# Wide products for the meta tokens, early weights and a second bank for the last ranking, in a hybrid decoder block

## The chip, the cores and the metric

The kernel runs on one core of one Trainium2 chip. Its time is device microseconds of one execution; before the change it is 4983.81 us, the median of three runs (4973.58 to 4983.83).

## What is computed

One decoder block on 1024 tokens of width 1024, in float32, with 16 meta tokens ahead of them. Two mixers read the same input: a gated linear recurrence (HGRN2, 8 heads) and a latent attention (16 heads). Their outputs are gated, added and projected, and the sum with the input is normalised. Then a PEER layer follows: per token and head, two scores against 128 sub-keys each, the 16 best of each, the 16 best of the 256 sums, and those 128 experts (8 heads by 16) are fetched, a row of `peer_u` and a row of `peer_v` each. Cut to what matters here:

```python
f = lower_bound + (1 - lower_bound) * sigmoid(h @ w_f)      # also of the 16 meta tokens
i = h @ w_i                                                 # also of the 16 meta tokens
state = f[..., None] * state + einsum(1 - f, i)             # recurrence over meta, then real tokens
...
h = layer_norm(ALPHA * h + mixed)
q = (h @ w_query).reshape(T, 8, 2, 128)
s = einsum('thpd,hpnd->thpn', q, sub_keys)
s_top, i_top = top_k(s, 16)
best, sel = top_k(s_top[0] + s_top[1], 16)                  # gives experts and gates
a = einsum('tkd,td->tk', u_table[experts], h)
out = einsum('tk,tkd->td', gelu(a) * gates, v_table[experts])
```

## The kernel before

The tokens go in four parts of 256 (`PARTS`, two blocks `NB` of 128 each), and each part goes through five stages: `hgrn`, `latent`, `attend`, `mix`, `norm`. A stage ends at `end_stage`: TensorE (PE), ScalarE (ACT), VectorE (DVE) and SyncE (SP) wait for one another. The ranking of a part (which experts each token takes) runs beside the `hgrn` stage of the next part; the last part has no next one, so its ranking stands alone at lines 860 to 875.

The experts' rows run as a second stream beside all of this, one step `q` for each of the 1024 (block, expert slot) pairs. GpSimd (POOL), line 1579, issues in strict order, for each step, one indirect DMA of 128 rows of `u` (512 KB, slot `q % 6`, two steps ahead) and one of `v` for a token 136 steps behind (`LAG`). A `u` transfer waits until VectorE has used its slot (semaphore `udot`, `u_dot`, line 1087), a `v` transfer until TensorE has (`vdone`, `v_token`, line 449). On PE, ACT and DVE a generator holds these steps, and `until(goal(part, stage, x))` advances it to a step number that is written down for each point of the main work (`QUOTA`, 48 steps for the last ranking). So in the last ranking each engine does 6 steps per head, and after it 220 steps with a `u` and a `v` transfer and 136 with a `v` transfer alone remain, whatever the time is.

The start (lines 495 to 516): for each of the 8 recurrence heads, TensorE takes 8 k-tiles of `wF` as the stationary operand with 16 meta tokens moving, then the meta tokens as the stationary operand with 128 columns of `wI` moving. There is one buffer for each weight, so SyncE (line 351) loads the next only when a product is done. Then come the sigmoid on ScalarE, six operations on VectorE (lines 1180 to 1192), eight transposes (line 505), a copy, eight small products and the copy of the state `S_all` (line 1194); only then `project` F, G, I, Q of part 0's first head (line 684) and the transpose of its keys (line 578). SyncE loads the tokens `XT` and these four weights after the last meta product (line 373).

The last ranking: SyncE (lines 360 to 367) loads a head's query weights `wpq` (2 x 512 KB, one buffer) when the head before has done its query products, and its sub-keys. TensorE makes the queries (32 matmuls of 256 columns) into PSUM bank 2, ScalarE copies them to `qT`, TensorE makes the scores into the same bank, ScalarE copies them to `SS`; the next queries must wait for that copy (`pse`). VectorE ranks (`rank`, line 1195), waiting for `pse` at the head of each round, with the gates of the head before (line 1209) in front. TensorE's order is queries, scores, then 6 steps of the expert stream, then the next queries. The indices of the `v` rows are turned at line 541 and copied at line 1290 once the ranking is done. The page prints most matmuls under line 441 (`mm`) and most ScalarE work under 826 (`run`). A float32 k-tile counts as two matmuls in the profile.

Of the kernel before, what the change touches and what calls it, by code (L numbers as in the profile page):

```python
# [21 lines left out]
P = 128  # L22
# [94 lines left out]
def build_program(nc, a):  # L117

    with ExitStack() as ctx:
# [61 lines left out]
        def at(off):  # L181
            top[0] = off
# [13 lines left out]
        at(0)  # L196
        UR = [new(D) for _ in range(NU)]
# [94 lines left out]

        def jobs_of(part, m):
# [51 lines left out]
        def _(sp):  # L345
            sp.dma_start(C[:], a["consts"]).then_inc(sem["c_in"], 16)
            sp.dma_start(y1, a["cross"]).then_inc(sem["c_in"], 16)
            sp.dma_start(PV[:], a["pvec"]).then_inc(sem["c_in"], 16)
            sp.dma_start(XM[:], a["xm"]).then_inc(sem["c_in"], 16)
            for h in range(HG):  # L350
                sp.wait_ge(sem["m_F"], h)
                sp.dma_start(wF, a["whg"][h, 0]).then_inc(sem["wF_in"], 16)
                sp.wait_ge(sem["m_I"], h)
                sp.dma_start(wI, a["whg"][h, 3]).then_inc(sem["wI_in"], 16)
            sp.wait_ge(sem["m_F"], HG)
            sp.wait_ge(sem["m_I"], HG)
# [12 lines left out]
            for part in range(PARTS):  # L369
# [69 lines left out]
        def _(pe):  # L439
# [63 lines left out]
            pe.wait_ge(sem["m_dve"], 6)  # L503
            for h in range(HG):
                last = pe.transpose(PS[0:META, 1536 + P * h:1536 + P * h + P], mks[:, META * h:META * h + META],
                                    ident)
            last.then_inc(sem["m_pe"], 1)
            pe.wait_ge(sem["m_act"], 3)
# [1157 lines left out]
```

## Time and profile before

| | |
|---|---|
| median of three runs | 4983.81 us |
| the profiled execution | 4984.61 us, its span 4982.8 us |
| TensorE busy | 4192.9 us, 84% |
| VectorE busy | 2543.0 us, 51% |
| GpSimd busy | 2255.6 us, 45% |
| ScalarE busy | 664.9 us, 13% |
| mean granted TensorE clock | 0.894 |
| DMA | 1367.5 MB, mean 274 GB/s |

The profile is one execution; its times are in microseconds from the span's start. 1.8 us of the execution's time lie outside the span. The granted clock is in parts of 2.4 GHz, so 0.50 is 1.2 GHz. A count in brackets is of instructions.

### The profile page before, as it was taken

The numbers are of one execution on the slowest core, as the hardware profiler recorded it, in microseconds if no ns is written. First come the engines' busy times: TensorE is split into PE (matmuls) and PEld (weight loads), VectorE is DVE, ScalarE is ACT, GpSimd is POOL, SyncE is SP. The second block draws the span as 40 slices with busy tenths as digits, with TensorE's granted clock in tenths as the row PEclk, the third lists the DMA queues.
The fourth block names the chain that finished last, engine by engine and source line by source line (L and its number), as shares of the span: only waits on it lengthen the run. The fifth ranks groups of instructions, "written<-read, shape, count | busy, mean of one in ns | idle before, by whom it ended". The sixth has DMA issues, their size and how long they took to land.

```text
span 4982.8 us, 51998 instructions
## 1 busy us (share of the span) xinstructions
PE 4192.9 (84%) x19476; PEld 2578.4 (52%) x19476; DVE 2543.0 (51%) x6173; ACT 664.9 (13%) x1420; POOL 2255.6 (45%) x2052
## 2 busy tenths in 40 slices
PE   8998998878889888899889888899989755666666
PEld 7876867755456576545456576555557431000000
DVE  2522028877533588645533588655543386444420
ACT  0212011112100121111210111122210010000000
POOL 0000001145755323567665323466665445777765
PEclk8989998899989998989999999999999876666689
DMA  4311444468999766889899766788899777999998
GB/s 147 115 43 47 141 157 150 133 223 277 342 350 379 286 221 233 292 302 337 304 349 378 296 219 223 274 310 315 298 328 356 291 246 272 402 409 406 407 374 346
DMA packets 371337, 1367.54 MB, mean 274 GB/s; under 512 B 41360, under 2 KB 45712, under 8 KB 364176
## 3 DMA queue, kind: packets, MB, share of 16 engines
q0 software_dynamic: 294912, 1073.87, 58.9%
q1 hardware_dynamic: 75024, 286.15, 16.1%
q10 hardware_dynamic: 1152, 4.19, 0.2%
q8 instruction: 157, 2.57, 0.2%
q14 instruction: 92, 0.75, 0.0%
HBM read 1359.85 MB, written 4.19 MB: 274 GB/s over the span
## 4 chain that ended last, share of the span: by engine, by line
PE 50%; DVE 16%; POOL 14%; DMA 11%; issue 7%; ACT 2%; DVEq 0%; PEldq 0%; PEld 0%; SPq 0%; ACTq 0%; POOLq 0%
PE PS L441 49%; DMA ARENA<-in_v,ARENA 9%; POOL ARENA L1599 7%; POOL ARENA L1589 7%; DVE ARENA L1091 3%; ACT ARENA L826 1%; PE PS L733 1%; DVE ARENA L1386 1%; DMA ARENA<-in_wout 1%; DVE ARENA L1271 1%; DVE ARENA L1276 1%; DVE ARENA L1330 1%; DVE ARENA L1263 1%; DVE ARENA L1235 1%; DVE ARENA L1489 1%
## 5 line engine op out<-in xcount | busy, mean ns | idle before, releaser
L441 PE MATMUL PS<-ARENA 128*128 128x256 f32 (+7 forms) x15184 | 3429.3, 462 | 698.2 <-DMA ARENA<-in_v,ARENA 448.0
L441 PEld LDWEIGHTS PS<-ARENA 128*128 128x128 f32 (+3 forms) x15184 | 2043.9, 176 | 1947.7 <-DMA ARENA<-in_v,ARENA 1002.4
L1589 POOL DMA_INDIRECT ARENA<-in_u,ARENA x1024 | 1164.8, 1137 | 2259.8 <-DVE ARENA L1091 1206.5
L1091 DVE CUSTOM_DVE_ANT_0 ARENA<-ARENA 128x1024 f32<-128x1024 f32 x1024 | 1224.5, 1219 | 334.2 <-DMA ARENA<-in_u,ARENA 333.1
L1599 POOL DMA_INDIRECT ARENA<-in_v,ARENA x1024 | 1090.6, 1065 | 449.1 <-issue 248.0
L826 ACT ACTIVATE ARENA<-PS 128x256 f32<-128x256 f32 (+6 forms) x608 | 261.2, 442 | 2645.3 <-PE PS L441 2642.1
L1489 DVE TENSOR_REDUCE ARENA<-PS 128x1 f32<-128x144 f32 (+7 forms) x128 | 99.2, 775 | 628.2 <-PE PS L441 628.0
L441 PE MATMUL PS<-ARENA,ckvn 128*128 128x128 f32 (+1 forms) x1536 | 202.4, 280 | 9.8 <-ACT ARENA L986 9.2
L441 PE MATMUL PS<-krT,ARENA 64*128 64x512 f32 (+3 forms) x448 | 195.1, 516 | 0.0
L441 PE MATMUL PS<-ckvn,ARENA 128*128 128x512 f32 (+2 forms) x512 | 179.9, 472 | 7.0 <-ACT ARENA L826 5.9
L441 PEld LDWEIGHTS PS<-ARENA,ckvn 128*128 128x128 f32 (+1 forms) x1536 | 172.1, 178 | 21.5 <-ACT ARENA L986 11.5
L826 ACT ACTIVATE ARENA<-PS,ARENA 128x144 f32<-128x144 f32 (+7 forms) x128 | 96.5, 754 | 639.9 <-DVE ARENA L1491 639.9
L1518 DVE TENSOR_TENSOR ARENA<-PS,ARENA 128x256 f32<-128x256 f32 x32 | 13.6, 425 | 272.6 <-PE PS L441 272.6
L1370 DVE SCALAR_TENSOR_TENSOR ARENA<-ARENA,PS 128x128 f32<-128x128 f32 x192 | 66.6, 347 | 155.4 <-PE PS L441 155.0
L826 ACT ACT_TABLE_LOAD x106 | 136.0, 1283 | 73.3 <-PE PS L441 70.3
L1522 DVE TENSOR_TENSOR ARENA<-PS,ARENA 128x256 f32<-128x256 f32 x32 | 13.6, 425 | 227.8 <-PE PS L441 227.8
L441 PEld LDWEIGHTS PS<-krT,ARENA 64*128 64x128 f32 x448 | 67.7, 189 | 113.9 <-issue 108.7
L733 PEld LDWEIGHTS PS<-C,ARENA 128*128 128x128 f32 (+1 forms) x704 | 78.1, 136 | 88.1 <-issue 76.1
L733 PE MATMUL PS<-C,ARENA 128*128 128x128 f32 (+1 forms) x704 | 119.3, 286 | 0.0
L441 PEld LDWEIGHTS PS<-ckvn,ARENA 128*128 128x128 f32 x512 | 83.2, 192 | 53.0 <-issue 33.0
L1113 DVE BATCH_NORM_STATS2 ARENA<-ARENA 128x6 f32<-128x512 f32 x16 | 10.3, 684 | 190.6 <-ACT ARENA L826 190.6
L1473 DVE COPY ARENA<-PS 128x512 f32<-128x512 f32 (+3 forms) x96 | 49.1, 511 | 87.6 <-PE PS L733 87.3
(147 smaller groups left out, 1914.3 us busy)
## 6 DMA issues: line engine op xcount, KB each, us to landing
ARENA<-in_whg SPq DMA_DIRECT2D x144, 512.0 KB, 4.7
ARENA<-in_wmix SPq DMA_DIRECT2D x96, 512.0 KB, 6.6
ARENA<-in_wmix SPq DMA_DIRECT2D x32, 1024.0 KB, 5.6
ARENA<-in_wpq SPq DMA_DIRECT2D x64, 512.0 KB, 4.9
ARENA<-in_wh SPq DMA_DIRECT2D x64, 448.0 KB, 5.2
ARENA<-in_u,ARENA POOLq DMA_INDIRECT x1024, 6.6
ARENA<-in_v,ARENA POOLq DMA_INDIRECT x1024, 6.6
ARENA<-in_wc SPq DMA_DIRECT2D x28, 512.0 KB, 7.9
```

What stands on the lines that cost most here:

```text
L441: return pe.matmul(out, lhsT, rhs, start=start, stop=stop, skip_group_check=True)
L733: last = pe.transpose(wide(bk)[0:r, cols(s)], PR[n % 2][:, P * t:P * t + r], ident)
L826: return act.activation(out, in_, func, **kw).then_inc(sem[done], 1)
L1091: dve.tensor_tensor_reduce(UR[slot], UR[slot], HB2[B // NB % 2][:, B % NB, :], 1.0, 0.0, ALU.mult, ALU.add, GA[B % 2][:, k:k + 1]).then_in ...
L1235: yield from wave(lambda s: dve.max_index(tI(s)[:, 8:16], tV(s)[:, 8:16], S(s)), 2 * NB, 5, "dv", B1)
L1263: tt(OH.rearrange("p (n r) -> p n r", r=TOP), bsf.rearrange("p b j z -> p (b j z)").unsqueeze(2).to_broadcast([P, NB * TOP * 2, TOP]), C[: ...
L1271: last = tt(oh[:, b], oh[:, b], tif[:, b].unsqueeze(1).to_broadcast([P, TOP, 2, TOP]), ALU.mult)
L1276: dve.tensor_reduce(osum.rearrange("p b j z -> p (b j z)"), OH.rearrange("p (n r) -> p n r", r=TOP), AX, ALU.add).then_inc(sem["dvc"], 1)
L1370: stt(Spp[(p + 1) % 2] if p < NPAIR - 1 else S_all[:, h, :], Spp[p % 2] if p else S_all[:, h, :], Dp[:, p:p + 1], bank(3 if p % 2 == 0 els ...
L1489: dve.reduce_max(smx[:, i:i + 1], PS[:, 0:nk], AX).then_inc(sem["mx"], 1)
L1589: pool.indirect_dma_start(UR[n % NU], None, a["u"], bass.IndirectOffsetOnAxis(ap=EIDX2[part % 2][:, B % NB, k:k + 1], axis=0)).then_inc(go ...
L1599: pool.indirect_dma_start(VR[T % NV], None, a["v"], bass.IndirectOffsetOnAxis(ap=VIDX2[part % 2][:, B % NB, t:t + 1], axis=0)).then_inc(go ...
```

## The change

The forget and input weights of the meta tokens come as four 2 MB arrays (`wm`, each 512 columns wide) into the buffers `WM`, which lie where the expert rows lie later. SyncE issues all four, the constants, `XT` and the first head's weights without waiting. TensorE makes four products with the 16 meta tokens stationary and 512 columns moving. The forget logits then stand as 16 rows, so ScalarE copies them to `mksT` and eight small products with an identity turn them. The rest of the meta work (`meta_state`: the transposes, the small products and the wait for `S_all`) moves behind `project` F and G of the first head. VectorE's sigmoid wait and its PSUM source follow (`m_act` 3, columns from 1024).

In the last ranking the query weights of heads 0 and 1 are loaded in the last `norm` stage, into `XT` and `YH`; those of heads 2 to 5 right after its end, all at once; those of 6 and 7 after the query products of heads 0 and 1. The sub-keys of six heads come in one transfer. Even and odd heads use PSUM banks 2 and 3, and TensorE makes the queries of head h + 1 right after the scores of head h, ahead of the 6 steps. Semaphore counts shift where a semaphore is shared (`wga_in` and its like by 16, `ln_in` by 16, `m_act` by 2).

```diff
+        at(0)
+        WM = [new3(KD, 512) for _ in range(4)]
...
+        LAST = PH * (PARTS - 1)
+        at(scratch - MH * TOK)
+        free = [new3(KD, P) for _ in range(8)]
+        keys_free = new(6 * 2 * P).rearrange("p (h j k) -> p h j k", h=6, j=2)
...
+        def query_weights(H, j):
+            h = H - LAST
+            if h < 0 or h == 6:
+                return wpq[j]
+            return whole(XT, j) if h in (0, 7) else whole(YH, j) if h == 1 else free[2 * (h - 2) + j]
...
+        def rank_bank(H):
+            return 2 + H % 2 if H >= LAST else 2
...
+            sp.dma_start(XM[:], a["xm"]).then_inc(sem["ln_in"], 16)
+            for z in range(2):
+                sp.dma_start(WM[z], a["wm"][0, z]).then_inc(sem[("wga_in", "wgb_in")[z]], 16)
             sp.dma_start(C[:], a["consts"]).then_inc(sem["c_in"], 16)
             sp.dma_start(y1, a["cross"]).then_inc(sem["c_in"], 16)
             sp.dma_start(PV[:], a["pvec"]).then_inc(sem["c_in"], 16)
-            sp.dma_start(XM[:], a["xm"]).then_inc(sem["c_in"], 16)
-            for h in range(HG):
-                sp.wait_ge(sem["m_F"], h)
-                sp.dma_start(wF, a["whg"][h, 0]).then_inc(sem["wF_in"], 16)
-                sp.wait_ge(sem["m_I"], h)
-                sp.dma_start(wI, a["whg"][h, 3]).then_inc(sem["wI_in"], 16)
-            sp.wait_ge(sem["m_F"], HG)
-            sp.wait_ge(sem["m_I"], HG)
+            for z in range(2):
+                sp.dma_start(WM[2 + z], a["wm"][1, z]).then_inc(sem[("wa_in", "wb_in")[z]], 16)
...
+                if part == PARTS - 1:
+                    for h in range(2):
+                        for j in range(2):
+                            sp.dma_start(query_weights(LAST + h, j), a["wpq"][h, j]).then_inc(sem["wpq_in"], 16)
+                    sp.wait_ge(sem["wo"], 2 * NB * PARTS)
+                    sp.dma_start(keys_free, a["wsk"][0:6].rearrange("h p j k -> p h j k")).then_inc(sem["wsk_in"], 16)
                 end_stage(sp, 5 * part + 4)
-            for H in range(PH * (PARTS - 1), PH * PARTS):
-                ranking(H)
-                sub_keys(H)
+            sp.wait_ge(sem["wpq_in"], 32 * LAST + 64)
+            for h in range(2, 6):
+                for j in range(2):
+                    sp.dma_start(query_weights(LAST + h, j), a["wpq"][h, j]).then_inc(sem["wpq_in"], 16)
+            sp.wait_ge(sem["wpq_in"], 32 * LAST + 192)
+            sp.wait_ge(sem["wsk_in"], 16 * LAST + 16)
+            for h in range(6, 8):
+                sp.wait_ge(sem["pq"], LAST + h - 6)
...
-            pe.wait_ge(sem["c_in"], 64)
-            for h in range(HG):
-                pe.wait_ge(sem["wF_in"], 16 * h + 16)
-                product(PS[:, h * META:h * META + META], lambda kt: wF[:, kt, :], lambda kt: XM[:, kt, :]
-                        ).then_inc(sem["m_F"], 1)
-                pe.wait_ge(sem["wI_in"], 16 * h + 16)
-                product(PS[0:META, h * P + 512:h * P + 512 + P], lambda kt: XM[:, kt, :], lambda kt: wI[:, kt, :]
-                        ).then_inc(sem["m_I"], 1)
...
+            pe.wait_ge(sem["ln_in"], 16)
+            for z in range(2):
+                pe.wait_ge(sem[("wga_in", "wgb_in")[z]], 16)
+                product(PS[0:META, 512 * z:512 * z + 512], lambda kt: XM[:, kt, :], lambda kt: WM[z][:, kt, :]
                         ).then_inc(sem["m_F"], 1)
+            pe.wait_ge(sem["wa_in"], 16)
+            product(PS[0:META, 1024:1536], lambda kt: XM[:, kt, :], lambda kt: WM[2][:, kt, :])
+            pe.wait_ge(sem["c_in"], 48)
             pe.wait_ge(sem["m_act"], 2)
             for h in range(HG):
+                last = mm(PS[:, 2048 + META * h:2048 + META * h + META], mksT[0:META, cols(h)], ident[0:META, 0:META],
                           True, True)
+            last.then_inc(sem["m_F"], 1)
+            pe.wait_ge(sem["wb_in"], 16)
+            product(PS[0:META, 1536:2048], lambda kt: XM[:, kt, :], lambda kt: WM[3][:, kt, :]).then_inc(sem["m_I"], 1)
+            def meta_state():
+                pe.wait_ge(sem["m_dve"], 6)
...
+                pe.wait_ge(sem["m_act"], 5)
...
+                pe.wait_ge(sem["m_dve"], 7)
...
             def rank_queries(H):
-                pe.wait_ge(sem["wpq_in"], 32 * H + 32)
-                pe.wait_ge(sem["pse"], H)
+                h = H - LAST
+                pe.wait_ge(sem["wpq_in"], 32 * H + 32 if h < 0 else 32 * LAST + (64 if h < 2 else 192 if h < 6 else 256))
+                pe.wait_ge(sem["pse"], H - (h > 0))
...
-                for name in "FGIQ":
+                for name in "FG":
+                    all_of(project(HG * part, name))
+                if part == 0:
+                    meta_state()
+                for name in "IQ":
                     all_of(project(HG * part, name))
...
+            for _ in rank_queries(LAST):
+                pass
             for h in range(PH):
-                H = PH * (PARTS - 1) + h
-                for _ in rank_queries(H):
-                    pass
-                rank_scores(H)
+                rank_scores(LAST + h)
+                if h < PH - 1:
+                    for _ in rank_queries(LAST + h + 1):
+                        pass
                 for x in range(4):
                     until(goal(PARTS, "rank", (h - 1 + (x + 1) / 4) / PH))
...
-            act.wait_ge(sem["m_F"], HG)
-            run(msg, PS[:, 0:P], ACT.Sigmoid, "m_act")
+            for z in range(2):
+                act.wait_ge(sem["m_F"], z + 1)
+                run(mksT[0:META, 512 * z:512 * z + 512], PS[0:META, 512 * z:512 * z + 512], ACT.Copy, "m_act")
+            act.wait_ge(sem["m_F"], 3)
+            run(msg, PS[:, 2048:2048 + P], ACT.Sigmoid, "m_act")
```


## Rows read from the trace of the kernel before

**Rows 1.** The page: the chain that ended last, by engine.
```profile
PE 50%; DVE 16%; POOL 14%; DMA 11%; issue 7%; ACT 2%; DVEq 0%; PEldq 0%; PEld 0%; SPq 0%; ACTq 0%; POOLq 0%
```

**Rows 2.** Stretches: width, busy time and (count) by engine, clock, DMA share, GB/s.
```profile
4.00:8.00 4.00, 0.00 (x0) 0.00 (x0) 0.00 (x0) 0.00 (x0) 0.00 (x0) 1.00 1.01 398
...
20.00:24.00 4.00, 3.72 (x18) 2.32 (x18) 0.00 (x0) 0.00 (x0) 0.00 (x0) 1.00 0.37 131
...
36.00:40.00 4.00, 4.00 (x20) 3.47 (x18) 0.00 (x0) 0.00 (x0) 0.00 (x0) 0.50 0.41 131
...
74.00:75.00 1.00, 1.00 (x4) 0.82 (x3) 0.00 (x0) 0.00 (x0) 0.00 (x0) 0.50 0.05 21
...
76.00:77.00 1.00, 1.00 (x6) 0.89 (x5) 0.00 (x0) 0.00 (x0) 0.00 (x0) 1.00 0.00 0
...
3993.00:4022.00 29.00, 14.77 (x56) 9.01 (x56) 22.18 (x76) 1.09 (x2) 13.57 (x12) 0.71 0.60 195
...
4310.00:4500.00 190.00, 122.01 (x315) 13.83 (x309) 96.19 (x159) 4.83 (x9) 145.48 (x147) 0.67 1.03 408
```

**Rows 3.** Timeline, first 90 us: start, us, engine, line, operation, count, idle before.
```profile
8.27 0.29 DVE L1161 CAST MB<-ARENA 128x256 uint8<-128x256 f32 x1 [5.08 <-DMA XM<-in_xm]
...
9.52 3.57 PE L441 MATMUL PS<-XM,ARENA 128*128 128x16 f32 x16 [9.52 <-DMA ARENA<-in_whg]
...
13.02 3.60 PE L441 MATMUL PS<-ARENA,XM 128*16 128x128 f32 x16
...
23.95 2.17 PE L441 MATMUL PS<-XM,ARENA 128*128 128x16 f32 x16
...
64.64 1.39 PE L505 MATMUL PS<-C,ARENA 128*16 128x128 f32 x8
...
71.12 16.39 PE L441 MATMUL PS<-ARENA 128*128 128x256 f32 x80 [1.71 <-DVE S_all L1194]
...
87.35 0.38 PE L578 MATMUL PS<-C,ARENA 128*128 128x128 f32 x2
```

**Rows 4.** TensorE's timeline: 512-column products at the low and the high clock.
```profile
3560.34 3.53 PE L441 MATMUL PS<-ckvn,ARENA 128*128 128x512 f32 x4
...
3587.61 1.88 PE L441 MATMUL PS<-ckvn,ARENA 128*128 128x512 f32 x4
...
3886.86 9.79 PE L441 MATMUL PS<-ARENA 128*32 128x512 f32 x44 [0.66 <-DMA ARENA<-in_v,ARENA]
```

**Rows 5.** The chain of waits into the last ranking: start, us, what.
```profile
3954.98 0.33 SPq L362
...
3955.35 9.03 DMA ARENA<-in_wpq
...
3964.47 10.01 PE PS L441 x32
...
3977.16 0.89 DVE ARENA L1231 x4
```

**Rows 6.** Waits of VectorE and of GpSimd, 3946 to 4215 us.
```profile
DVE ARENA L1231 <- ACT ARENA L826: 30.5, 1, 30.5
...
DVE ARENA L1209 <- ACT ARENA L826: 28.8, 5, 6.5
```
```profile
POOL ARENA L1599 <- PE PS L441: 1.8, 6, 0.3
```

**Rows 7.** Timeline around one head of the last ranking, the third.
```profile
4008.38 11.19 PE L441 MATMUL PS<-ARENA 128*32 128x512 f32 x36 [2.95 <-DMA ARENA<-in_v,ARENA]
...
4014.57 1.22 DVE L1091 CUSTOM_DVE_ANT_0 ARENA<-ARENA 128x1024 f32<-128x1024 f32 x1
...
4021.51 0.60 ACT L826 ACTIVATE ARENA<-PS 128x512 f32<-128x512 f32 x1 [1.31 <-PE PS L441]
...
4022.26 0.19 DVE L1209 TENSOR_REDUCE ARENA<-ARENA 128x2 f32<-128x32 f32 x1 [6.46 <-ACT ARENA L826]
```

**Rows 8.** The groups of line 1209: ns min/median/max, first and last start in us.
```profile
L1209 DVE TENSOR_REDUCE ARENA<-ARENA x8: 131/185/188, 3992.7 to 4189.0; 128x2 f32<-128x32 f32 x8
```

More of the change, by code:

```diff
@@ L512, in _ @@
                           True, True)
-            last.then_inc(sem["m_pe"], 1)
-            pe.wait_ge(sem["m_dve"], 7)
+            last.then_inc(sem["m_F"], 1)
[3 more added lines that the diff above has]
+                pe.wait_ge(sem["m_dve"], 6)
+                for h in range(HG):
+                    last = pe.transpose(PS[0:META, 2560 + P * h:2560 + P * h + P], mks[:, META * h:META * h + META],
+                                        ident)
+                last.then_inc(sem["m_pe"], 1)
+                pe.wait_ge(sem["m_act"], 5)
+                for h in range(HG):
+                    last = mm(PS[:, 1024 + P * h:1024 + P * h + P], mksT[0:META, cols(h)], miT[0:META, cols(h)],
+                              True, True)
+                last.then_inc(sem["m_pe"], 1)
+                pe.wait_ge(sem["m_dve"], 7)
@@ L516, in rank_queries @@
             def rank_queries(H):
-                pe.wait_ge(sem["wpq_in"], 32 * H + 32)
-                pe.wait_ge(sem["pse"], H)
+                h = H - LAST
+                pe.wait_ge(sem["wpq_in"], 32 * H + 32 if h < 0 else 32 * LAST + (64 if h < 2 else 192 if h < 6 else 256))
+                pe.wait_ge(sem["pse"], H - (h > 0))
                 for j in range(2):
                     for kt in range(KD):
-                        last = mm(wide(2)[:, TOK * j:TOK * j + TOK], wpq[j][:, kt, :], HT[:, kt, :], kt == 0, kt == KD - 1)
+                        last = mm(wide(rank_bank(H))[:, TOK * j:TOK * j + TOK], query_weights(H, j)[:, kt, :],
+                                  HT[:, kt, :], kt == 0, kt == KD - 1)
@@ L533, in rank_scores @@
                         c = P * (NB * j + b)
-                        last = mm(wide(2)[:, c:c + P], qT[:, j, cols(b)], wsk[:, j, :], True, True)
+                        last = mm(wide(rank_bank(H))[:, c:c + P], qT[:, j, cols(b)], sub_key(H, j), True, True)
                 last.then_inc(sem["ps"], 1)
@@ L883, in rank_queries @@
                 act.wait_ge(sem["ps"], H)
-                run(qT.rearrange("p j t -> p (j t)"), wide(2), ACT.Copy, "pqe")
+                run(qT.rearrange("p j t -> p (j t)"), wide(rank_bank(H)), ACT.Copy, "pqe")
             def rank_scores(H):
@@ L889, in rank_scores @@
                 act.wait_ge(sem["t2nd"], H * 2)
-                run(SS.rearrange("p j b k -> p (j b k)"), wide(2), ACT.Copy, "pse")
+                run(SS.rearrange("p j b k -> p (j b k)"), wide(rank_bank(H)), ACT.Copy, "pse")
             def softmax(H):
@@ L1193, in _ @@
             dve.wait_ge(sem["m_pe"], 2)
-            dve.tensor_copy(S_all[:], PS[:, 2560:2560 + HG * P]).then_inc(sem["m_dve"], 1)
+            dve.tensor_copy(S_all[:], PS[:, 1024:1024 + HG * P]).then_inc(sem["m_dve"], 1)
             dve.wait_ge(sem["m_dve"], 7)
@@ L1534, in _ @@
                 dve.wait_ge(sem["xk_in"], 16 * part + 16)
-                dve.wait_ge(sem["ln_in"], 16 * part + 16)
+                dve.wait_ge(sem["ln_in"], 16 * part + 32)
                 for b in range(NB):
@@ L1642 @@
         "whg": whg.transpose(3, 0, 1, 2, 4),
+        "wm": np.stack([tiles(m).reshape(P, KD, 2, 512).transpose(2, 0, 1, 3) for m in (f, i)]),
         "wc": tiles(wc).reshape(P, KD, 7, P).transpose(2, 0, 1, 3),
```

38 lines of the change are left out of this document (20 added, 18 removed).

## The prediction

> **What bounds the kernel now.** I read the chain that ended last first. TensorE (PE) holds half of it, VectorE, GpSimd and the DMAs share the rest [rows 1], so no single engine bounds the kernel and each stage must be read by itself. Then the stretches. After the last ranking the DMA engines are full: share 1.03 at 408 GB/s, with two transfers per step in the stretch from 4310 [rows 2]. The steps left at that point are fixed in number (220 with two transfers, 136 with one), so what the ranking takes less, the end takes less. At the start no expert step runs; the stages of part 0 are one chain through PE, and a microsecond saved there reaches the end too. Last, the timelines and waits of the two places that the change touches.
>
> At the start PE waits for weights until 9.52, makes the sixteen meta products until 64.6, the transposes begin at 64.64, and F of the first head begins at 71.12 after the copy of `S_all`; the key transposes are at 87.35 [rows 3]. The products are at 1.2 GHz most of the time. The clock column shows 1.00 up to 24 us, but the durations contradict it: a product of 16 columns takes 3.57 us there and 2.17 at 23.95, and the 128-column product takes the same 3.60 as later at a granted 0.50 [rows 2, 3]. I trust the durations.
>
> In the last ranking VectorE waits 30.5 us for the first scores, and 28.8 us in five later waits, the longest 6.46 [rows 6, 7].
>
> **The start, worked out.** Before, SyncE's first 1.95 MB are flagged at 8.27 and 0.52 MB more let PE begin at 9.52 [rows 3]. The changed kernel needs 64 KB and 2.10 MB first, 2.16 MB, which lies between: 8.9 us. A product has sixteen matmuls (two per k-tile) of 512 columns. Four such take 1.88 us at the high and 3.53 at the low clock [rows 4]; less about 0.15 of pipeline that is paid once, sixteen take 6.9 and 13.7. So at the high clock all four take 27.5, at the low 54.7; the old sixteen took 55.1.
>
> Which clock is the dispute. For the high one: row reads of 512 columns with only 32 stationary columns ran 44 in 9.79 us, two at a time beside each other, which is the high rate [rows 4]; and F's stream from 71.12 was still at 0.50 in 74 to 75 and at 1.00 in 76 to 77 [rows 2]. For the low one: the meta products streamed nearly without a gap from 9.52 to 23.9 and stayed slow [rows 3]. Only every other one of those resembles the new products, and the fast row at 23.95 follows right behind one of that kind, so I side with the high clock, and charge its late start as F's was: slow for about 4.6 us, 2.3 us lost.
>
> The Trainium skill ("TensorE: Matmul & The Clock Gate", the section on why this matters for your kernels) says that a continuously busy TensorE gets the full clock. By that the new products would be fast and the sum 4924; but the row of a busy PE at half speed for 14 us speaks against reading it so simply, and with the low clock the sum would be 4949.
>
> Data: at 398 GB/s [rows 2] 2.10 MB take 5.3 us and the constants (1.88 MB) 4.7. The second array lands at 14.2, the constants 18.9, the third 24.2, the fourth 29.5, tokens and first weights (3.15 MB) at 37.4. The products: 8.9 to 18.1 (6.9 and 2.3), 25.0, 31.9. The third waits for nothing, by 0.8 us. The eight small products load 128 columns and move 16, like an old F product: 2.2, with 0.2 around, 34.3. The fourth: 41.2, and 1.0 for a clock that may slip after the small ones, between 0 and 3.4: 42.2. F and G: half of the first head's four, 6.9, to 49.1. The sigmoid and VectorE's six operations lie beside the fourth product; were it not there they would cost some 3 us. `meta_state` now takes what it took from 64.64 to 71.12, 6.5: 55.6. I and Q: 6.9, and 2.3 for a clock that sinks in `meta_state` as it was low at 71.12: 64.8. The transposes then start at 64.9 and not 87.35: **22.5 us less**. VectorE's chain for head 0 now comes after the `S_all` copy, but ends by about 61, under I and Q. SyncE's later loads start earlier and meet no other traffic: nothing. Bounds for the start: all clocks high, 28; low in the wide products, 54.7 for 29.8, so 2.4 lost in place of the 22.5.
>
> **The last ranking, worked out.** SyncE issues the first query weights at 3954.98, PE starts at 3964.47 after 9.03 us of transfer, and its products take 10.01 [rows 5]. With the weights already there PE starts about 0.8 after the stage's end, at 3955.8: **8.7 less**. The 2 MB are behind the output weights and the residual rows in SyncE's queue, so those aren't delayed; the expert rows that share the DMAs then are used only 15 us later. The 4 MB for heads 2 to 5 come while GpSimd pauses for VectorE; PE wants them some 25 us later: nothing, and 5 us if the pause were filled.
>
> Per head: PE finishes the last `v` row of a head, then makes queries (row of 36: 4 for a `v` row, 32 for queries, 4008.38 to 4019.57), then scores; the scores' copy starts at 4021.51, while VectorE's last dot ends at 4015.8 [rows 7]. With the queries made ahead and in another bank, the last `v` row (about 4010.3) is followed by the scores (1.1), the copy (0.8) and the softmax (0.2): 4012.4, 3.4 us before VectorE asks. All five waits go: **28.8 less** [rows 6]. Bounds: nothing, if another wait fills them, and 28.8. What is late next is VectorE itself: 196.3 us from the first to the last L1209 [rows 8], less 28.8, over 7 heads is 23.9 a head. PE's work is below that: queries 8.6, scores 1.1, 0.8 of waiting, six `v` rows of 1.1 to 1.9; about 20. Moved past: the queries now stand ahead of six steps; GpSimd waited for PE only 1.8 us in this stretch [rows 6], and its six slots hold a head's rows. The added waits: SyncE's for the output products stands ahead of the keys and the stage's end, which PE reaches 20 us later; PE's for the constants (18.9) and the copies is over by 31.9; SyncE's for the burst holds back only the weights of heads 6 and 7. The wait for the turned indices after the ranking stays.
>
> **Sum.** 4984.6 of the profiled execution (span 4982.8 and 1.8 around), less 22.5, 8.7 and 28.8, is 4924.6. That execution is 0.8 above the median of the runs: **4924**.
>
> **Rivals.** (a) The wide products stay at 1.2 GHz: 54.7 for 29.8, 24.9 lost, 4949. For it, rows 3; against it, rows 4. Chance 0.11. (b) Another wait takes the place of VectorE's: scores come no earlier because `v` rows pile up behind the queries at the low clock (PE's clock is 0.71 there [rows 2]; with all of it low PE has 13.7 + 11.5 + 2 = 27 us a head, over 23.9, so 3 us for each of seven heads, 4945), or fully, 4953. Chance 0.14. (c) Both, so that the change gives the 8.7 alone: 4975, no change by the bound of 0.2% (10 us, about what a measurement of this kernel can tell from no change). Chance 0.03. (d) Slower: the queries ahead of the `v` rows close a loop. If PE's `v` rows wait 10.5 us per head for the queries, GpSimd (in order) for PE, the `u` rows for GpSimd and VectorE's dots for those, the head costs 23.9 + 10.5 = 34.4 against 28.0 now. Seven heads give +45, less 31.2: 4997. It decides from 32.5 us a head, where the six slots no longer bridge the delay. Against it stand the 1.8 us of GpSimd. Chance 0.03. That the early weights come late, so the 8.7 fail, is inside the main case's range.
>
> **How the numbers follow.** Main case 0.69, its own range 4913 to 4934 (start 17 to 28, ranking 33 to 38, and 5 us for how the parts between fall, half of what the three runs differ by). With 80% wanted, the range reaches to (a) and (b): 4911 to 4953. The time is the main case's, 4924. Faster by over 0.2% is all but (c), (d): 0.94, 0.03, 0.03.
>
> **What would show it.** Three products of 6.9 us and one of about 9 before 42 us; key transposes near 65; PE's first ranking queries 0.8 us after the stage's end; VectorE without waits for ScalarE at L1209's counterpart, heads 24 us apart; the tail unchanged at 408 GB/s. Wrong: wide products of 13.7 us (a), waits at the head's start or for `u` rows (b, d), GpSimd waiting for PE (d), or a tail that is longer than before.

## The result, and the profile after

The changed kernel takes **4906.94 us** (median of four executions, 4902.70 to 4924.78) against 4983.65 (four, 4973.58 to 4983.83) for the kernel before: a ratio of 0.9845 with an interval of 0.9817 to 0.9873. It is 76.7 us faster; the forecast was 60 us, and the lower end of its range 4911. Timed again, beside more executions of the kernel before, it took 4918.16 against 4977.44, a ratio of 0.9867 (0.9832 to 0.9901), 59.3 us. Much of what follows is about those two numbers. The profiled execution took 4902.7 us, its span 4900.9.

**The start.** TensorE's timeline of the changed kernel, first 64 us (start, us, engine, line, operation, count, idle before):

```profile
9.41 23.52 PE L477 MATMUL PS<-ARENA,XM 128*16 128x512 f32 x48 [9.41 <-DMA ARENA<-in_wm]
32.86 1.95 PE L477 MATMUL PS<-C,ARENA 16*128 16x16 f32 x16
34.75 7.04 PE L477 MATMUL PS<-ARENA,XM 128*16 128x512 f32 x16
41.72 7.17 PE L477 MATMUL PS<-ARENA 128*128 128x256 f32 x32
48.73 1.04 PE L551 MATMUL PS<-C,ARENA 128*16 128x128 f32 x8
50.87 2.28 PE L477 MATMUL PS<-ARENA 16*128 16x128 f32 x16 [1.10 <-ACT ARENA L879]
54.46 9.62 PE L477 MATMUL PS<-ARENA 128*128 128x128 f32 x48 [1.31 <-DVE S_all L1250]
63.92 0.38 PE L625 MATMUL PS<-C,ARENA 128*128 128x128 f32 x2
```

The first row is three products without a gap, the third the last product, at 7.04 us: the high rate, as in [rows 4]. No row waits for weights after the first. The key transposes are at 63.92, where they were at 87.35 [rows 3]. Where in the first row the clock rises is seen in TensorE's weight loads, one ahead of each matmul (the first number is the start):

```profile
13.63 0.15 PEld L477 LDWEIGHTS PS<-ARENA,XM 128*16 128x16 f32 x1 [0.70 <-issue]
14.49 0.15 PEld L477 LDWEIGHTS PS<-ARENA,XM 128*16 128x16 f32 x1 [0.70 <-issue]
15.17 0.10 PEld L477 LDWEIGHTS PS<-ARENA,XM 128*16 128x16 f32 x1 [0.54 <-issue]
15.60 0.10 PEld L477 LDWEIGHTS PS<-ARENA,XM 128*16 128x16 f32 x1 [0.33 <-issue]
```

They are 0.86 us apart up to 14.49 and 0.43 after 15.17. TensorE was slow for 5.8 us.

**Into the last ranking.** The chain of waits (start, us, what) around the stage's end at 3916.4, which answers to [rows 5]:

```profile
3916.65 8.76 PE PS L477 x32
3925.47 0.61 ACT ARENA L879
3926.22 1.15 PE PS L477 x8
3927.39 0.61 ACT ARENA L879
3928.09 0.89 DVE ARENA L1287 x4
```

No transfer stands ahead of the query products any more. From the stage's end (SyncE's first issue behind it: 3916.37 here, 3954.98 in [rows 5]) to VectorE's first maximum are 11.7 us, where it was 22.2.

**The ranking.** Its gates (L1265, L1209 before) in the groups of the changed kernel:

```profile
L1265 DVE TENSOR_REDUCE ARENA<-ARENA x8: 132/180/182, 3943.6 to 4110.7; 128x2 f32<-128x32 f32 x8
```

The window from the first to the last: width, then busy time and count of PE, PEld, DVE, ACT and POOL, clock, DMA share and GB/s:

```profile
3943.60:4110.70 167.10, 105.39 (x391) 50.67 (x385) 162.31 (x552) 13.74 (x29) 91.60 (x81) 0.69 0.75 255
```

From the first gate to the last are 167.1 us, 196.3 before [rows 8]. VectorE is busy for 162.3 of them, 97%, and the list of its waits in this stretch is empty, where [rows 6] had 28.8 us in five. GpSimd's waits in the same stretch (what waited for what, us in total, times, longest):

```profile
POOL ARENA L1645 <- DVE ARENA L1147: 81.8, 24, 28.1
...
POOL ARENA L1655 <- PE PS L477: 1.2, 4, 0.3
```

GpSimd waits for VectorE 81.8 us, for TensorE 1.2. A head takes 23.9 us (167.1 / 7).

**Where the time went**, stage by stage (us; "ends" are starts of the named instruction, the middle runs from the first key transposes to the end of the last norm, the tail from the last gate to the end of the span):

| stage | before | changed | less | changed, second trace | before, three more traces |
|---|---|---|---|---|---|
| start, to the key transposes | 87.4 | 63.9 | 23.4 | 64.2 | 88.9, 88.3, 89.2 |
| middle | 3867.6 | 3852.4 | 15.2 | 3872.2 | 3862.0, 3863.6, 3880.0 |
| into the ranking | 22.2 | 11.7 | 10.5 | 12.1 | 21.6, 22.4, 21.4 |
| first maximum to first gate | 15.5 | 15.5 | 0 | 15.5 | 15.5, 15.5, 15.5 |
| ranking, first to last gate | 196.3 | 167.1 | 29.2 | 167.1 | 195.2, 196.3, 195.2 |
| tail | 793.8 | 790.2 | 3.6 | 796.9 | 795.5, 804.5, 794.6 |
| span | 4982.8 | 4900.9 | 81.9 | 4928.0 | 4978.8, 4990.6, 4995.8 |

The three stages that the change touches give 63.1 us, and each is the same within some 2 us in the other traces. The middle and the tail, where the change leaves the work as it was, gave another 18.8 in the first pair of traces. In the other traces they are partly longer and partly shorter.

### The profile page after: what moved, and what is told of

It reads as the page before. It is cut to its first block, busy times and chain, and to the rows that moved or that the text cites. A ratio compares the mean times of both kernels' runs of the same rounds, so it can differ in the third digit from the quotient of the medians.

```text
span 4900.9 us, 51632 instructions
## 1 busy us (share of the span) xinstructions
PE 4166.6 (85%) x19300; PEld 2546.4 (52%) x19300; DVE 2542.7 (52%) x6173; ACT 665.6 (14%) x1422; POOL 2252.0 (46%) x2052
## 4 chain that ended last, share of the span: by engine, by line
PE 50%; DVE 17%; POOL 13%; DMA 10%; issue 7%; ACT 2%; DVEq 0%; PEldq 0%; SPq 0%; PEld 0%; ACTq 0%; POOLq 0%
PE PS L477 49%; DMA ARENA<-in_v,ARENA 9%; POOL ARENA L1645 7%; POOL ARENA L1655 7%; DVE ARENA L1147 3%; ACT ARENA L879 1%; PE PS L784 1%; DVE ARENA L1327 1%; DVE ARENA L1442 1%; DMA ARENA<-in_wout 1%; DVE ARENA L1332 1%; DVE ARENA L1319 1%; DMA ARENA<-in_wc 1%; DVE ARENA L1386 1%; DVE ARENA L1545 1%
## 5 line engine op out<-in xcount | busy, mean ns | idle before, releaser
L477 PE MATMUL PS<-ARENA 128*128 128x256 f32 (+6 forms) x15184 | 3425.0, 461 | 645.6 <-DMA ARENA<-in_v,ARENA 417.5
L477 PEld LDWEIGHTS PS<-ARENA 128*128 128x128 f32 (+2 forms) x15184 | 2044.6, 176 | 1892.9 <-DMA ARENA<-in_v,ARENA 973.5
L1655 POOL DMA_INDIRECT ARENA<-in_v,ARENA x1024 | 1076.1, 1051 | 435.4 <-issue 261.2
L879 ACT ACTIVATE ARENA<-PS 128x256 f32<-128x256 f32 (+5 forms) x610 | 262.1, 443 | 2558.6 <-PE PS L477 2548.5
L477 PEld LDWEIGHTS PS<-ARENA,ckvn 128*128 128x128 f32 (+1 forms) x1536 | 172.9, 178 | 21.4 <-ACT ARENA L1042 11.5
L1574 DVE TENSOR_TENSOR ARENA<-PS,ARENA 128x256 f32<-128x256 f32 x32 | 13.6, 425 | 277.1 <-PE PS L477 277.1
L1578 DVE TENSOR_TENSOR ARENA<-PS,ARENA 128x256 f32<-128x256 f32 x32 | 13.6, 425 | 226.2 <-PE PS L477 226.2
L477 PEld LDWEIGHTS PS<-krT,ARENA 64*128 64x128 f32 x448 | 67.8, 189 | 111.8 <-issue 106.3
L1169 DVE BATCH_NORM_STATS2 ARENA<-ARENA 128x6 f32<-128x512 f32 x16 | 10.3, 683 | 189.3 <-ACT ARENA L879 189.3
L879 ACT ACTIVATE ARENA<-ARENA 128x32 f32<-128x32 f32 (+3 forms) x64 | 24.1, 377 | 506.9 <-DVE ARENA L1156 275.4
```

Source lines behind the costliest of these rows:

```text
L477: return pe.matmul(out, lhsT, rhs, start=start, stop=stop, skip_group_check=True)
L879: return act.activation(out, in_, func, **kw).then_inc(sem[done], 1)
L1655: pool.indirect_dma_start(VR[T % NV], None, a["v"], bass.IndirectOffsetOnAxis(ap=VIDX2[part % 2][:, B % NB, t:t + 1], axis=0)).then_inc(go ...
```

## The experiments

Two theories. The first: the change gives three fixed pieces (start, into the ranking, ranking), each by the cause that the forecast named, and what is beyond them is chance in the stages between. The rival: the middle is shorter because of the change, and one or another of the causes is not the one named. The diffs are against the changed kernel. Kernels that were compared with each other ran on one chip, beside executions of the kernel before: 4977.44 us for the halves, 4991.4 (seven) for `late_queries`, `one_bank`, `no_preload` and `cols128`, 4981.03 (seven) for the other edits of the start, 4993.1 (one) for the delayed ones.

### Each half alone

`start_only` has the new start and the old ranking: its loads, shown here, and its order, tiles and bank too:

```diff
-            sp.wait_ge(sem["wpq_in"], 32 * LAST + 64)
-            for h in range(2, 6):
...
+            for H in range(PH * (PARTS - 1), PH * PARTS):
+                ranking(H)
+                sub_keys(H)
```
 `rank_only` has the new ranking and the old start, `after_again` is the changed kernel, `before_again` the kernel before.

> The start of the change alone (wide meta products, early weights, meta_state behind F and G); the last ranking is that of before. Theory A (the middle stages differ by chance from run to run, and the start gives 23 us): the key transposes near 63.9 us, the time 4983.7 less 23 = 4960, within 10 us, and the attend stage of part 2 anywhere between its lengths in the two traces so far. Theory B (the start also shortens the attend stage of part 2, which gave 16 us in the changed kernel's trace): 4944, with that stage short again.

> The last ranking of the change alone; everything up to the norm stage of part 3 is that of before. Theory A: 4983.7 less 40 to 43 (10.5 into the ranking, 29.2 in it, up to 3 behind it) = 4942, and the stages up to the ranking as in the trace of before within 5 us or, if chance is larger than thought, not. Theory B (the middle gain belongs to the start): the same 4942, the middle stages as before. If the two parts' gains add up, start and ranking alone give together what the whole change gives, 76.7 us; by theory A some 65, with the rest chance.

> The changed kernel once more, for a second trace and five more times. Theory A: the median lies between 4907 and 4925 and the part 2 attend stage differs from the first trace by some us. Theory B: 4907 within 3 us and the stage as short as in the first trace.

> The kernel before once more, for a second trace. Theory A: its part 2 attend stage differs from the first trace by up to 16 us. Theory B: it is as long as in the first trace, within 3 us.

Measured beside the kernel before at 4977.44 (23 executions, 4958.77 to 5021.23): `start_only` 4958.01, ratio 0.9953 (0.993 to 0.9976), 19.4 us less; `rank_only` 4952.04, ratio 0.9939 (0.9913 to 0.9965), 25.4 less; `after_again` 4918.16, 59.3 less; `before_again` 4980.55 (one execution). In the traces each half has its own pieces and only those: key transposes at 63.32 in `start_only`, with a ranking of 192.8 and 21.9 into it; 11.3 into the ranking and 167.1 for it in `rank_only`, with key transposes at 86.44. The medians of the halves add up to 44.8, less than the whole's 59.3, but the intervals (12 to 35, 17 to 43, 49 to 84) leave room for that. The ranking's half was expected to give 40 to 43 and gave 25.4: its pieces are all in the trace, but in the executions they are only just inside the interval. The middle was 3885.2 in `start_only` and 3855.8 in `rank_only`, whose code there differs by the early loads in the last norm stage alone. The one with the new start has the longer middle, against the rival.

### What hid the queries: the order, not the second bank

`late_queries` puts them back ahead of their own scores, keeping the loads and the bank:

```diff
-            for _ in rank_queries(LAST):
-                pass
             for h in range(PH):
-                rank_scores(LAST + h)
-                if h < PH - 1:
-                    for _ in rank_queries(LAST + h + 1):
-                        pass
+                H = PH * (PARTS - 1) + h
+                for _ in rank_queries(H):
+                    pass
+                rank_scores(H)
```

> The changed kernel with the queries of a head again behind the six steps of the head before (early weights and two banks kept). Read by stages, as the middle scatters with the clock. Theory A (the order alone hid the queries): VectorE waits again 5 to 6.5 us before five heads, the ranking from the first to the last gate takes 196 and not 167 us, the stretch from the norm stage's end to the end about 1018 us. Theory B (weights and banks did it): it stays at 167 and 985 to 992.

4937.69, ratio 0.9894 (0.9864 to 0.9924). The five waits are back, in VectorE's list (L1263 here is the gate's line):

```profile
DVE ARENA L1263 <- ACT ARENA L877: 28.1, 5, 7.0
DVE ARENA L1285 <- ACT ARENA L877: 20.4, 1, 20.4
```

and the ranking takes 195.7 us. `one_bank` keeps the new order and gives all heads one bank, so that a head's queries wait for the copy of the scores before them:

```diff
-            return 2 + H % 2 if H >= LAST else 2
+            return 2
...
-                pe.wait_ge(sem["pse"], H - (h > 0))
+                pe.wait_ge(sem["pse"], H)
```

> The changed kernel with bank 2 alone, so that the next head's queries wait for the copy of the scores. Theory A: a wait of 0.8 us on TensorE per head that nothing sees: ranking 167 us, norm end to end 985 to 992. Theory B (the second bank is what lets the queries go ahead): ranking 190 or more. The copy itself must wait for VectorE's index copies of the head before, which are done by then.

4923.2, ratio 0.987 (0.9839 to 0.9902), and a ranking of 167.2: nothing is lost. The wait that the second bank saves is TensorE's, and TensorE is busy for only 105.4 of the ranking's 167.1 us (the window above). Of the order and the second bank it is the order that gives the 29 us. The early loads, by which a head's weights are there when its queries come up, were kept in both kernels; what the order would give without them isn't shown. The medians of the executions of the two kernels are only 14.5 us apart, with intervals of about 15 us to either side of each, so it is the traces that show the 28.5.

### What the early weights give

`no_preload` issues the first two heads' weights behind the stage's end, in one burst:

```diff
                 if part == PARTS - 1:
-                    for h in range(2):
-                        for j in range(2):
-                            sp.dma_start(query_weights(LAST + h, j), a["wpq"][h, j]).then_inc(sem["wpq_in"], 16)
...
                 end_stage(sp, 5 * part + 4)
+            for h in range(2):
+                for j in range(2):
+                    sp.dma_start(query_weights(LAST + h, j), a["wpq"][h, j]).then_inc(sem["wpq_in"], 16)
```

> The changed kernel with the weights of heads 0 and 1 loaded after the norm stage's end, ahead of the others. Theory A: TensorE waits about 9 us at the start of the ranking and nothing later: from the norm stage's end to the first rank operation 21 us and not 11.7, the rest as in the changed kernel. Theory B (the burst of 6 MB costs more): over 25 us.

4931.31, ratio 0.9896 (0.9858 to 0.9934). Its chain of waits:

```profile
3917.98 0.34 SPq L459
...
3919.47 13.02 DMA ARENA<-in_wpq
3932.58 9.02 PE PS L477 x32
```

From the stage's end to the first maximum are 26.3 us, over the 22.2 of before. From SyncE's first issue (3917.98) to PE's start are 14.6 us and not 9.5 [rows 5], since PE's wait asks for two heads' weights at once (SyncE's four issues are part of this: the 13.02 count from the last of them). Theory A's 21 us was a miss. The time is that of theory B, but not for its reason: SyncE waits for these four loads before it issues the weights of heads 2 to 5, so no 6 MB are under way together. So the early loads are worth 14.6 us in this kernel and the 10.5 measured against the kernel before. The ranking stays at 167.1.

### What made the start faster

Four edits of the start. `cols128` keeps tiles, loads and order and makes each wide product as four of 128 columns:

```diff
+            def narrow(_, z):
+                for c in range(0, 512, P):
+                    last = product(PS[0:META, 512 * z + c:512 * z + c + P], lambda kt: XM[:, kt, :],
+                                   lambda kt: WM[z][:, kt, c:c + P])
+                return last
```

> The changed kernel with each 512-column meta product cut into four of 128 columns; weights as early, tokens stationary. Theory A (the clock rises with streaming columns, however they are cut): each array still takes 7 to 8 us once the clock is up, the key transposes at 64 to 67 us. Theory B (narrow products stay slow as in the kernel before): 3.6 us for each of 128 columns, 57 us for the four arrays, the key transposes at 88 to 92 us.

4929.89, ratio 0.9878 (0.9852 to 0.9904); TensorE's timeline:

```profile
9.85 22.82 PE L477 MATMUL PS<-ARENA,XM 128*16 128x128 f32 x192 [9.85 <-DMA ARENA<-in_wm]
32.60 1.95 PE L477 MATMUL PS<-C,ARENA 16*128 16x16 f32 x16
34.48 7.16 PE L477 MATMUL PS<-ARENA,XM 128*16 128x128 f32 x64
```

As fast as the wide ones (22.82 against 23.52, 7.16 against 7.04), and the key transposes are at 62.85. The width gives nothing. `old_form` waits for all four arrays first and then makes the sixteen products of the kernel before, in its two alternating forms:

```diff
             for h in range(HG):
...
+                c = P * (h % 4)
+                last = product(PS[:, 2048 + h * META:2048 + h * META + META], lambda kt: WM[h // 4][:, kt, c:c + P],
+                               lambda kt: XM[:, kt, :])
...
+                last = product(PS[0:META, 1024 + h * P:1024 + h * P + P], lambda kt: XM[:, kt, :],
+                               lambda kt: WM[2 + h // 4][:, kt, c:c + P])
```

> The changed kernel with the sixteen meta products in their old forms, in turn: 128 columns of the forget weights stationary with 16 tokens moving, then the tokens stationary with 128 columns moving. They begin when all four arrays are there (about 30 us), so no wait for data lies between them. Theory A (the alternation with the weight-bound form keeps the clock low most of the time): 45 to 56 us for the sixteen, 2.8 to 3.5 each. Theory B (a busy TensorE gets the full clock; before, the gaps for weights had kept it low): the first ones slow, then 2.1 and 1.8 us, together 33 to 36.

TensorE's timeline:

```profile
28.80 3.57 PE L477 MATMUL PS<-XM,ARENA 128*128 128x16 f32 x16 [28.80 <-DMA ARENA<-in_wm]
32.30 3.60 PE L477 MATMUL PS<-ARENA,XM 128*16 128x128 f32 x16
35.82 1.96 PE L477 MATMUL PS<-XM,ARENA 128*128 128x16 f32 x16
37.71 1.92 PE L477 MATMUL PS<-ARENA,XM 128*16 128x128 f32 x16
...
60.14 1.92 PE L477 MATMUL PS<-ARENA,XM 128*16 128x128 f32 x16
61.99 7.17 PE L477 MATMUL PS<-ARENA 128*128 128x256 f32 x32
```

One execution, 4953.42 us. The same sixteen products that took 55.1 us in the kernel before [rows 3] take 33.2 here (28.80 to 61.99), and after 7 us each of them is at the high rate. So the form doesn't make them slow. What differs is that all weights are there before the first product.

How waiting for each load makes the old start slow is shown only in part. Its sixteen products took 54.8 to 57.2 us in the five traces that have it, whether TensorE stood idle for 2.5 us of them (`before_again`) or for 10.7 (`rank_only`): either the products are slow, 3.6 us each, or a product is fast and a gap for weights follows. And the slow ones need no gap beside them. The windows over two stretches of the old start in `before_again` (columns as in the window over the ranking):

```profile
9.48:30.74 21.26, 21.26 (x96) 17.14 (x96) 0.54 (x3) 1.06 (x1) 0.00 (x0) 1.00 0.38 132
43.06:58.92 15.86, 15.86 (x73) 12.30 (x70) 0.00 (x0) 0.00 (x0) 0.00 (x0) 0.50 0.43 143
```

TensorE is busy without a gap in both. The first holds six products of 3.6 us, the low rate whatever the clock column says, and in the second the granted clock is 0.50. The Trainium skill ("TensorE: Matmul & The Clock Gate", the section on why this matters for your kernels) says that a continuously busy TensorE gets the full clock; the rows of `old_form` agree, 1.9 us a product after the first two, and these two windows don't, and the measurement decides. What held the clock down there stays open. `old_form` also has no transfers beside its products after 35 us and begins 19 us later, and neither was tested by itself.

`wide_waits` is the other half of that test, the wide products with each array loaded when the one before is done:

```diff
-            for z in range(2):
-                sp.dma_start(WM[2 + z], a["wm"][1, z]).then_inc(sem[("wa_in", "wb_in")[z]], 16)
+            for z, name in ((1, "wgb_in"), (2, "wa_in"), (3, "wb_in")):
+                sp.wait_ge(sem["m_F"], z)
+                sp.dma_start(WM[z], a["wm"][z // 2, z % 2]).then_inc(sem[name], 16)
```

> The changed kernel with each of the last three meta arrays issued only when the product before it is done (the small products for the fourth), as the kernel before did with its buffers. Theory A (early loads give about two thirds of the gain at the start, the form the rest): each of three loads stands bare with 6 to 7.5 us, the clock sinks in the gaps and each product takes 8.5 to 10 us: the key transposes at 88 to 95, no better than the kernel before. Theory B (the form alone suffices): below 80.

TensorE's timeline:

```profile
9.37 8.35 PE L477 MATMUL PS<-ARENA,XM 128*16 128x512 f32 x16 [9.37 <-DMA ARENA<-in_wm]
25.65 8.75 PE L477 MATMUL PS<-ARENA,XM 128*16 128x512 f32 x16 [7.93 <-DMA ARENA<-in_wm]
42.15 9.03 PE L477 MATMUL PS<-ARENA,XM 128*16 128x512 f32 x16 [7.76 <-DMA ARENA<-in_wm]
...
60.82 9.93 PE L477 MATMUL PS<-ARENA,XM 128*16 128x512 f32 x16 [7.76 <-DMA ARENA<-in_wm]
```

Three gaps of 7.8 us, and products of 8.4 to 9.9 in place of 7.04, since each gap costs the clock too. The key transposes are at 91.95, later than the 87.35 of before: without the early loads the wide form gives nothing. In time (one execution) it was 4938.36, within what single executions differ by; the start is read from the trace. `state_first` moves `meta_state` ahead of F and G:

```diff
+                if part == 0:
+                    meta_state()
                 for name in "FG":
                     all_of(project(HG * part, name))
-                if part == 0:
-                    meta_state()
```

> The changed kernel with meta_state again ahead of F and G. VectorE's operations on the gate (2 us) then lie beside the fourth product still, but the copy of the input rows (1.0 us) and the wait for the state stand alone, and the chain for head 0 starts with F. Theory A (the place behind F and G hides almost nothing but lets the row copy and ScalarE's work pass): key transposes 0.5 to 2 us later than 63.9. Theory B (the place matters through the clock, which sinks in meta_state): 2 to 4 us later, as four projections and not two start slow.

One execution, 4945.31. The key transposes are at 63.11, 0.8 earlier than in the changed kernel: its place gives nothing, which neither expectation had. TensorE's waits in it are the same in both places, 1.1 us for ScalarE and 1.3 for `S_all`. `quarters` cuts the first array into four loads, so that TensorE can begin on the first:

```diff
-            for z in range(2):
-                sp.dma_start(WM[z], a["wm"][0, z]).then_inc(sem[("wga_in", "wgb_in")[z]], 16)
+            for k0, k1, name in [(0, 2, 'wga_in'), (2, 4, 'w1q'), (4, 6, 'w2q'), (6, 8, 'w3q')]:
+                sp.dma_start(WM[0][:, k0:k1], a["wm"][0, 0][:, k0:k1]).then_inc(sem[name], 16)
+            sp.dma_start(WM[1], a["wm"][0, 1]).then_inc(sem["wgb_in"], 16)
```

> The changed kernel with the first meta array loaded in four transfers, each with its own semaphore, so that TensorE can begin with the first two k-tiles. Theory A: it starts at about 4.5 to 6 us in place of 9.4, computes at the low clock while the rest lands, and then waits for the second or third array (14 and 24 us), so that 2 to 4 us remain: key transposes at 60 to 62. Theory B (the arrays set the pace from there on): below 1 us. In the whole time neither can be told from the changed kernel, as runs differ by more.

4910.57 (4901.40 to 4920.01, four executions), ratio 0.9851 (0.9818 to 0.9885). TensorE begins at 6.07 and not 9.41, but in its timeline:

```profile
6.07 16.16 PE L479 MATMUL PS<-ARENA,XM 128*16 128x512 f32 x32 [6.07 <-DMA ARENA<-in_wm]
24.08 7.04 PE L479 MATMUL PS<-ARENA,XM 128*16 128x512 f32 x16 [1.84 <-DMA ARENA<-in_wm]
```

1.84 us go again to a wait for the third array, and the key transposes are at 62.41, 1.5 us earlier. That can't be told from nothing in the times.

### The middle: does the change shorten it?

In two kernels the new start is delayed to the old moment by products on weights that are there already, whose results nobody reads:

```diff
+            for n_ in (KD, KD, KD, 3):
+                product(PS[0:META, 3584:4096], lambda kt: XM[:, kt, :], lambda kt: WM[3][:, kt, :], n_)
```

`delayed_a` and `delayed_b` are the same kernel twice, `before_3` and `before_4` the kernel before.

> The kernel before, a third trace. Theory C (part 0's attend and mix stages are longer with the new start): 388 to 392 us again. Theory D (chance): anywhere from 388 to 403.

> The kernel before, a fourth trace. Theory C: 388 to 392 us for part 0's attend and mix stages. Theory D: anywhere from 388 to 403.

> The changed kernel with 3.4 more wide products on TensorE behind the fourth one, whose results nobody reads: it reaches the key transposes 23.5 us later, about when the kernel before does (87.4 us). Theory C1 (the moment of arrival sets how the clock falls in part 0's attend stage): its attend and mix stages take 388 to 392 us. Theory C2 (something else of the change does, such as where the arrays lie): 395 to 403. Theory D (chance): no telling; both delayed traces then differ from each other.

> The same delayed kernel, a second trace. Theory C1: 388 to 392 us again. Theory C2: 395 to 403 again. Theory D: another value than the first.

One execution each: 4992.37, 4997.61, 4945.73 and 4955.15. What is read is the stretch of part 0's `latent`, `attend` and `mix` stages, where no expert step runs. The window over it in `before_3` (columns as above):

```profile
266.20:654.40 388.20, 353.38 (x1704) 284.44 (x1703) 67.82 (x224) 58.56 (x203) 0.00 (x0) 0.96 0.28 88
```

In `delayed_b`:

```profile
264.40:663.00 398.60, 364.63 (x1703) 289.67 (x1701) 67.79 (x224) 59.15 (x203) 0.00 (x0) 0.93 0.27 86
```

In the changed kernel's first trace:

```profile
241.20:636.00 394.80, 360.32 (x1702) 287.78 (x1700) 67.85 (x224) 58.67 (x203) 0.00 (x0) 0.94 0.28 87
```

And in `quarters`:

```profile
239.30:642.40 403.10, 369.41 (x1704) 293.70 (x1702) 67.89 (x224) 59.38 (x203) 0.00 (x0) 0.92 0.27 85
```

The same 1700 matmuls take 388 us at a granted clock of 0.96 and 403 at 0.92, and VectorE's busy time is the same 67.8 to 67.9 in all. The kernel before had 388.2 in `before_3` and 397.9 in `before_4`, the delayed one 391.7 and 398.6: one and the same kernel gives a short and a long one. Over the eighteen traces of this case the stretch's length follows TensorE's busy time, nine tenths of it, with a correlation of 0.999. For the same three stages of part 2, where the first pair of traces differed most (740.1 against 723.7), the changed kernel gave both values. The window over it in its first trace:

```profile
1981.70:2705.40 723.70, 664.70 (x3293) 401.49 (x3292) 346.82 (x726) 116.27 (x256) 475.42 (x395) 0.96 0.91 334
```

And in the second, `after_again`:

```profile
1983.70:2726.10 742.40, 683.90 (x3293) 409.37 (x3291) 346.70 (x726) 116.61 (x256) 475.46 (x395) 0.93 0.89 326
```

In part 0, though, chance isn't all. In the nine traces with the new start undelayed its stretch takes 394.8 to 403.1 us, with a mean of 399.1; in the five with the old start 388.2 to 397.9, mean 391.5, and four of these five are below all nine. The four others that arrive late (`old_form`, `wide_waits` and the delayed ones) have 391.7 to 398.6. So the new start seems to cost some 7 us there, by a lower clock (0.92 to 0.94 against 0.94 to 0.96); the delayed pair, with one value near either end, doesn't settle whether the moment of arrival does it.

Over the whole middle this is gone. From the end of part 0's `hgrn` stage to the end of the last norm the nine traces have a mean of 3689.5 us, the five with the old start 3688.1. The difference of 1.4 us has an interval from about 12 shorter to 15 longer, worked out from the scatter of the two groups. The change as such doesn't shorten the middle by the 15.2 us of the first pair; a few us either way can't be told.

The executions without a trace say the same, as each has its mean granted clock. In the 23 of the kernel before on one chip the time correlates with it at -0.83, about 3.7 us for 0.001. In the ten of the changed kernel:

| mean clock | time, us |
|---|---|
| 0.899 | 4902.7, 4906.5, 4907.1, 4911.1 |
| 0.897 | 4907.4 |
| 0.894 to 0.896 | 4917.1, 4919.3, 4928.7 |
| 0.890 to 0.893 | 4924.8, 4929.8 |

Three of the first four executions had 0.897 or more, of the later six two. (The mean clocks of two kernels aren't compared with this: the change takes out stretches with a low clock, which lifts the mean by itself.)

## Why the prediction was off by 17 us

**The start: right in size, 23.4 for 22.5, and in part for the wrong reason.** PE began at 9.41 (forecast 8.9), the three products took 23.5 us, slow for 5.8 of them (4.6), the fourth took 7.04; the slip of the clock behind the small products, 1.0 in the sum, didn't come. That the new products are fast was right. The reason given for it, their form (wide, and like only every other of the old products), wasn't: `cols128` and `old_form` show that width and form make no difference once all weights are there. The choice between the clocks was right by luck in so far. Nor is the row that the prediction set against the Trainium skill's rule, a busy PE at half speed for 14 us, explained: `before_again` has it for 21 us without a gap. Rival (a) fell. (Its 13.7 us for a slow product would be 13.5 by its own row, four times 3.53 less 0.15.)

**Into the ranking: right in kind, 10.5 for 8.7.** PE's products start 0.3 us after the stage's end (forecast 0.8) and take 8.76 and not 10.01 [rows 5]: of the 1.8 us more, 1.2 are the products'.

**The ranking: right, 29.2 for 28.8.** All waits are gone, VectorE is the bound, 23.9 us a head as worked out, and GpSimd hardly waits for PE. Rivals (b), (c) and (d) fell. The second bank, which the prediction took for a part of the cause, isn't one.

**The step that failed** is the term of the range for everything that the change doesn't touch: "5 us for how the parts between fall, half of what the three runs differ by". The fixed pieces give 63.1 us by the traces, 60 by the forecast; the measurement gave 76.7 because the parts between were 18.8 us shorter in the profiled pair (15.2 and 3.6) and clocks were high in three of the four executions of the changed kernel. In the medians 13.6 us (76.7 less 63.1) lay outside the pieces, against a term of 5. Three executions of the kernel before lay within 10.3 us, but 23 lay within 62.5 (4958.77 to 5021.23) and ten of the changed one within 27.1. Half of the spread of three was far too little for it; a term of 14 us would have fitted what came, and the main case's own range would have reached 9 us further, to 4904. (The 5 us also stand at the lower end alone: 4983.8 less 17 and 33 is 4934, and the term would make it 4939.) That the first four executions came out on the fast side was chance, as far as the six later ones show. That 60 us was the right centre is borne out by the second measurement (59.3), within its interval of some 17 us to either side.

**What stays open:** what sets the clock that one execution is granted and another isn't. The traces show that it differs in stages of identical work and moves the time; they don't show why, nor why part 0 has less of it behind the new start. The Trainium skill ("TensorE: Matmul & The Clock Gate", the section on the clock gate) says that the point at which the clock rises varies from one execution of a kernel to the next; the old start agrees, whose third product, from 16.5 us on, is fast in `before_4` (1.96 us) and slow in `before_again` (3.60). Which of its rises and falls in the middle make up the difference wasn't followed.

## What to carry to other kernels

When an in-order engine makes an input that another will ask for later, make it one unit ahead, with what it is made from loaded in time: here the order gave 29 us and the second buffer nothing, since the engine that would wait for the single one had time to spare. A stall for weights costs its own length and can cost the clock after it (gaps of 7.8 us, then products of 8.4 to 9.9 in place of 7.04), so look for loads that can be in flight from the first microsecond before changing the form of the products. Before a range is set, ask how much of the span is paced by TensorE at a varying clock, and don't take three close executions for the spread.

## What was not expected of the hardware

- The clock column reads 1.00 in the first microseconds while the matmuls are 0.86 us apart, twice the later 0.43. The durations are to be believed there, before and after the change.
- Stages of identical work differ between traces of one kernel on one core, with the granted clock: by 18.7 us in 742 for three stages of part 2 (0.96 and 0.93), by 9.7 in 398 for those of part 0. By single executions, an edit worth 10 us can't be judged in this kernel; by the stage's ends in a trace it can.
- TensorE can be busy without a gap for 21 us and stay at the low rate (`before_again`, six products of 3.6 us), where the same products went to the high rate after 7 us in `old_form`.
- With two heads' query weights behind a stage's end, TensorE starts 14.6 us after SyncE's first issue, with one head's 9.5 [rows 5]: the second megabyte costs 5.1 us.
